# ScalarE's table sets, the last group of two attentions, and the order inside a delta-rule head

**Trace summary.** One profiled execution on the slowest core, in us unless ns is written; L12 is line 12 of the kernel. 1 busy time (PEld: TensorE's weight loads), 2 busy tenths in 40 slices (PEclk: granted clock), 3 DMA queues, 4 the chain that ended last, 5 costly groups with the idle time before them and its releaser, 6 DMA issues.

```text
span 1570.3 us, 24780 instructions
## 1 busy us (share of the span) xinstructions
PE 1462.8 (93%) x9948; PEld 964.3 (61%) x9948; DVE 569.0 (36%) x1245; ACT 417.5 (27%) x894; POOL 108.9 (7%) x127
## 2 busy tenths in 40 slices
PE   6998999999898799999799999999999769999998
PEld 3554777776665577777477777778765454333333
DVE  2233322233233232222346555665552341111124
ACT  3222321221222322211233344443431311111112
POOL 2000000000000000000030222112210000000001
PEclk9999999999999799999899999999999979999999
DMA  8332444442511344443442033321331359999960
GB/s 281 107 120 101 167 157 141 141 140 89 194 75 60 128 134 160 160 145 122 129 126 82 18 94 95 96 70 28 122 121 54 158 202 398 416 420 420 419 274 27
DMA packets 114409, 250.93 MB, mean 160 GB/s; under 512 B 5088, under 2 KB 83040, under 8 KB 101904
## 3 DMA queue, kind: packets, MB, share of 16 engines
q1 hardware_dynamic: 113568, 247.34, 43.8%
q0 software_dynamic: 752, 2.29, 0.5%
HBM read 244.34 MB, written 1.08 MB: 156 GB/s over the span
## 4 chain that ended last, share of the span: by engine, by line
PE 83%; ACT 6%; DVE 6%; issue 2%; DMA 2%; SPq 0%; DVEq 0%; POOL 0%
PE wb L885 19%; PE acc L904 10%; PE wb L1289 7%; PE wb L783 6%; PE wb L1006 5%; PE acc L861 4%; PE wb L1326 4%; PE wb L1075 4%; PE acc L1312 4%; PE wb L1011 3%; PE acc L1128 2%; PE acc L1135 2%; PE acc L1403 2%; PE wb L786 1%; PE wb L1273 1%
## 5 line engine op out<-in xcount | busy, mean ns | idle before, releaser
L885 PE MATMUL wb<-hT,W 128*128 128x256 f32 x1408 | 308.0, 379 | 0.6 <-DVE hT L1827 0.6
L885 PEld LDWEIGHTS wb<-hT,W 128*128 128x128 f32 x1408 | 267.4, 190 | 45.1 <-issue 9.6
L904 PE MATMUL acc<-W,work 128*128 128x512 f32 x352 | 154.8, 592 | 2.1 <-DVE work L1915 2.1
L1006 PE MATMUL wb<-hT,W 128*128 128x256 f32 x512 | 126.3, 393 | 2.6 <-DMA W<-in_gdn_w_in_dram 2.6
L904 PEld LDWEIGHTS acc<-W,work 128*128 128x128 f32 x352 | 66.7, 190 | 78.4 <-issue 77.3
L1289 PE MATMUL wb<-W,work 128*64 128x512 f32 x512 | 112.7, 592 | 0.0
L1503 ACT ACTIVATE work<-work,cols 128x256 f32<-128x256 f32 x88 | 48.0, 592 | 218.5 <-DVE work L1895 218.3
L1006 PEld LDWEIGHTS wb<-hT,W 128*128 128x128 f32 x512 | 94.5, 193 | 16.4 <-DMA W<-in_gdn_w_in_dram 3.0
L783 PE MATMUL wb<-W,hT 128*128 128x384 f32 x256 | 90.7, 505 | 11.3 <-DMA W<-in_att_heads_dram 11.3
L1895 DVE TENSOR_TENSOR work<-wb,work 128x512 f32<-128x512 f32 x44 | 30.4, 691 | 166.2 <-PE wb L885 156.1
L1289 PEld LDWEIGHTS wb<-W,work 128*64 128x64 f32 x512 | 37.1, 137 | 72.0 <-issue 71.9
(11 more groups left out here) (347 smaller groups left out, 2089.7 us busy)
## 6 DMA issues: line engine op xcount, KB each, us to landing
W<-in_experts_gate_up_dram SPq DMA_DIRECT2D x64, 1024.0 KB, 11.2
W<-in_w_up_dram SPq DMA_DIRECT2D x44, 1024.0 KB, 7.6
W<-in_w_down_dram SPq DMA_DIRECT2D x22, 1024.0 KB, 5.0
W<-in_gdn_w_in_dram SPq DMA_DIRECT2D x16, 1024.0 KB, 9.4
wide<-in_experts_down_dram SPq DMA_DIRECT2D x16, 1024.0 KB, 12.0
work<-in_experts_down_dram SPq DMA_DIRECT2D x16, 1024.0 KB, 12.1
W<-in_att_heads_dram SPq DMA_DIRECT2D x24, 512.0 KB, 6.5
W<-in_gdn_w_in_dram SPq DMA_DIRECT2D x16, 512.0 KB, 5.3
```

Source lines behind the costliest of these rows:

```text
L885: ins = pe.matmul(wb[:, bank, half * T:(half + 1) * T], w[:, kt, f * P:(f + 1) * P], hT[:, kt, :], start=kt == 0, stop=kt == KT - 1)
L904: ins = pe.matmul(all_acc[2 * t + n], aT[:, s, f, t * P:(t + 1) * P], w_down(s)[:, f, n * 512:(n + 1) * 512], start=False, stop=False, ski ...
L1006: ins = pe.matmul(wb[:, tile // 2, tile % 2 * T:(tile % 2 + 1) * T], w[:, k, tile % 2 * P:(tile % 2 + 1) * P], hT[:, k, :], start=k == 0, ...
```

**Old kernel.**

| | before |
|---|---|
| median of 3 runs | 1573.6 us |
| the profiled execution: its time, its span | 1572.14 us, 1570.3 us |
| granted TensorE clock, mean | 0.975 |
| busy: TensorE, VectorE, ScalarE, GpSimd | 1462.8 (93%), 569.0 (36%), 417.5 (27%), 108.9 us (7%) |
| chain that ended last: TensorE, ScalarE, VectorE | 83%, 6%, 6% |
| table loads on ScalarE | 71, 1.28 us each |
| experts (1284 to 1525): TensorE busy | 239.22 of 241 us, clock 1.00 |
| end of attention 1, FFN 1's start (500 to 538): TensorE busy | 25.17 of 38 us, clock 0.73 |

**Reference program.**

```python
# layer 0: 16 heads of 64, causal (one block of 256 keys); layer 1: 4 key/value heads, window 128, a sink per head
q = partial_rope(heads(rmsnorm(x, attn_norm[l]) @ w_q), cos, sin)      # k likewise, 16 of 64 columns turned
m = maximum(max(logits), sink); e = exp(logits - m)
p = e / (sum(e) + exp(sink - m))                                       # the sink in layer 1 only
x = x + (p @ v) @ w_o
u = conv_b + sum(conv_w[j] * shift(rmsnorm(x) @ w_up, j)); gate, val = split(u)
x = x + (silu(gate) * val) @ w_down
x = rmsnorm(x, final_norm)                                             # after both layers

# second block: 8 key heads of 128, two value heads each, forward and reversed in time, chunks of 64 tokens
q, k, v = split(silu(dwconv(x @ w_qkv, 5 taps))); q, k = l2norm(q), l2norm(k)
g = -exp(a_log) * softplus(a + dt_bias); beta = sigmoid(b)
lhs = eye + (beta k) k^T * decay * (1 - eye)                           # unit lower triangular
u = solve(lhs, beta v); w = solve(lhs, beta k exp(gc))
o = q_dec S + attn (u - w S);  S = S * g_last + k_dec^T (u - w S)      # chunk after chunk
x = layernorm(2**0.25 * x + (rms(o_fwd + o_bwd) * norm_w * silu(z)) @ w_out)
x = layernorm(2**0.25 * x + moe(x)); x = x + sigmoid(x @ w_gate) * (p @ w_proj)
```

**Modification.** Attention 1's key columns stand in the weights once (384 columns, three loads of 512 KB as in attention 0), and the keys are brought into both partition halves by two products with the identity per token tile. In both attentions the last group but one leaves its output projection to the last group (`last_body`), which turns its heads first, scores its pairs (two in attention 1, in separate banks and with buffers of their own), then does the older output, and only then turns the probabilities; ScalarE and VectorE take both pairs in order. The final norm goes by token tile. In the delta rule seven chunks instead of eight run early, the last chunk moves behind the norms' product, the turn of the values behind the state product (on ScalarE its copy out behind `Sst`), and the first head's `ztanh` ahead of its `norms`.

```diff
-        AW = 448
+        AW = 384
...
-            att.append(Stage(f"att{l}", n, 3 + l, 1, counts, att[0] if l else None))
+            att.append(Stage(f"att{l}", n, 3, 1, counts, att[0] if l else None))
...
-            return view(s, KT * 448, (l + 1, D))
+            return view(s, KT * 384, (l + 1, D))
...
-                            ins = pe.matmul(wb[:, t, 256:448], hkT[:, k, tok], w[:, k, 256:448],
+                            ins = pe.matmul(wb[:, t, 256:384], hkT[:, k, tok], w[:, k, 256:384],
...
-                        ins = pe.transpose(wb[:, 3, t * P:(t + 1) * P], st[:, s, t, kcol:kcol + P], ident)
+                        if l == 0:
+                            ins = pe.transpose(wb[:, 3, t * P:(t + 1) * P], st[:, s, t, kcol:kcol + P], ident)
+                        else:
+                            for h in range(2):
+                                ins = pe.matmul(wb[h * HD:(h + 1) * HD, 3, t * P:(t + 1) * P],
+                                                st[:, s, t, kcol:kcol + HD], ident, start=True, stop=True)
                     ins.then_inc(g.heads_transposed, 1)
+
...
+                def score(p, at):
+                    for lo, hi in ((0, P), (P, 3 * P)):
+                        for h in range(2):
+                            rw = slice(h * HD, (h + 1) * HD)
+                            ins = pe.matmul(wb[:, at + h, lo:hi], qT[rw, p, lo:lo + P], kT[rw, 0:hi - lo],
+                                            start=True, stop=True)
...
+                def turn_probs(m, at, pr):
+                    pe.wait_ge(g.normed, g.before["normed"] + 4 * (m + 1))
+                    for h in range(2):
+                        pe.transpose(wb[:, at + h, 0:P], pr[:, h, 0:P], ident)
+                        pe.transpose(wb[:, at + h, P:2 * P], pr[:, h, 129:257], ident)
+                        ins = pe.transpose(wb[:, at + h, 2 * P:3 * P], pr[:, h, 257:385], ident)
+                    ins.then_inc(g.probs_transposed, 1)
...
+                def attend(m, s, at, pt):
+                    pe.wait_ge(g.pt_ready_act, g.before["pt_ready_act"] + m + 1)
+                    pe.wait_ge(g.pt_ready_dve, g.before["pt_ready_dve"] + m + 1)
...
+                def output(s, parts, last=False):
+                    for t, f in parts:
+                        for n in range(2):
+                            ins = pe.matmul(all_acc[2 * t + n], oT[:, f, t * P:(t + 1) * P],
+                                            w_o(l, s)[:, f, n * 512:(n + 1) * 512],
+                                            start=False, stop=False, skip_group_check=True)
+                        if last and (t, f) == (0, g.pairs - 1):
+                            ins.then_inc(s_acc, 1)
+                    return ins
...
+                    if isinstance(i, int) and i == g.n - 2:
+                        return
...
+                def last_body(i, s):
+                    before = output_parts()
+                    turn_heads(i, s)
+                    g.back_loaded(pe, i - 1, 1 - s)
+                    if g.pairs > 1:
+                        output(1 - s, before[:1])
+                        before = before[1:]
+                    pe.wait_ge(g.qT_ready, g.before["qT_ready"] + i + 1)
+                    pe.wait_ge(g.kT_ready, g.before["kT_ready"] + i + 1)
+                    score(0, 2)
+                    if g.pairs > 1:
+                        score(1, 0)
+                    output(1 - s, before).then_inc(g.used, 1)
+                    turn_probs(g.pairs * i, 2, PR)
+                    if g.pairs > 1:
+                        turn_probs(g.pairs * i + 1, 0, PR1)
+                    attend(g.pairs * i, s, 2, PT)
+                    if g.pairs > 1:
+                        attend(g.pairs * i + 1, s, 0, PT1)
+                    g.back_loaded(pe, i, s)
+                    for f in range(g.pairs):
+                        pe.wait_ge(g.oT_ready, g.before["oT_ready"] + g.pairs * i + f + 1)
+                        if f == 0:
+                            output(s, [(0, 0)], last=True)
+                    output(s, output_parts()[1:], last=True).then_inc(g.used, 1)
...
+                for t in range(TT):
+                    pe.wait_ge(s_xres, 2 * need - 1 + t)
+                    for b in range(4):
...
-                early = 8
+                early = 7
...
-                    fill(len(chunks), 1)
+                    fill(1, 1)
...
                     if more:
                         norms(i + 1)
+                        fill(len(chunks), 0)
...
                     if more:
                         decay_sums(i + 1)
-                        turn_values(i + 1)
...
+                    if more:
+                        turn_values(i + 1)
...
-                        fill_early(4, 0)
+                        fill_early(3, 0)
...
+                    act.preload_act_table_set("trig_and_small")
...
-                act.activation(root_of_eps[:], const("eps"), ACT.Sqrt)
+                act.preload_act_table_set("sqrt_and_others")
...
+                    if l and not more:
+                        m = g.pairs * i
+                        exps(m, SM, PR, nm, rs)
+                        exps(m + 1, SM1, PR1, nm1, rs1)
+                        probs(m, 2, PT)
+                        probs(m + 1, 0, PT1)
+                        act.wait_ge(g.used, g.before["used"] + i)
+                        attended(m, 0, 2)
+                        attended(m + 1, 1, 0)
+                        return
...
+                act.preload_act_table_set("natural_log_exp_and_others")
...
                         ztanh(i + 1)
+                        act.preload_act_table_set("natural_log_exp_and_others")
                         norms(i + 1)
-                        values(i + 1, 1 - s)
                     act.wait_ge(gd.s, i + 1)
                     act.activation(Sst[:].rearrange("p d v c -> p (d v c)"), acc[:, 1, :], ACT.Copy)\
                         .then_inc(gd.sev, 1)
                     if more:
+                        values(i + 1, 1 - s)
...
+                    if i < GH - 2:
+                        act.preload_act_table_set("exp_and_others")
+                act.preload_act_table_set("exp_and_others")
                 for step in (1, 3, 2, 4, 5):
                     front(0, 0, step)
+                ztanh(0)
+                act.preload_act_table_set("natural_log_exp_and_others")
                 norms(0)
-                ztanh(0)
                 values(0, 0)
                 decays(0)
                 keys(0, 0)
                 first_inverse(0)
+                act.preload_act_table_set("exp_and_others")
...
+                    if l and not more:
+                        m = g.pairs * i
+                        maxima(m, 2, SM, nm)
+                        maxima(m + 1, 0, SM1, nm1)
+                        normed(m, PR, rs, rr)
+                        normed(m + 1, PR1, rs1, rr1)
+                        probs(m, 2, PT)
+                        probs(m + 1, 0, PT1)
+                        return
...
+            def add_and_final_norm(c, g):
                 for t in range(TT):
-                    dve.scalar_tensor_tensor(xres[:, t, :], xres[:, t, :], rstd[:, t:t + 1], gain[:], ALU.mult,
-                                             ALU.mult).then_inc(s_xres, 1)
+                    if t == 0:
+                        dve.wait_ge(s_acc, c + 1)
+                    else:
+                        dve.wait_ge(g.used, g.before["used"] + g.n)
+                    dve.tensor_tensor(xres[:, t, :].rearrange("p (n c) -> p n c", n=2), acc[:, 2 * t:2 * t + 2, :],
+                                      xres[:, t, :].rearrange("p (n c) -> p n c", n=2), ALU.add)\
+                        .then_inc(s_xres, 1)
+                    if t:
+                        dve.wait_ge(s_xres, 2 * c + 1)
+                        dve.scalar_tensor_tensor(xres[:, 0, :], xres[:, 0, :], rstd[:, 0:1], gain[:], ALU.mult,
+                                                 ALU.mult).then_inc(s_xres, 1)
+                    dve.wait_ge(s_sum, 2 * c + 3 + t)
+                    dve.tensor_scalar(ss[:, t:t + 1], ss[:, t:t + 1], 1.0 / D, EPS, ALU.mult, ALU.add)\
+                        .then_inc(s_ms, 1)
+                    dve.wait_ge(s_root, c + 2 + t)
+                    link(dve.reciprocal(rstd[:, t:t + 1], rstd[:, t:t + 1]))
+                dve.scalar_tensor_tensor(xres[:, 1, :], xres[:, 1, :], rstd[:, 1:2], gain[:], ALU.mult,
+                                         ALU.mult).then_inc(s_xres, 1)
...
-    heads = _np.concatenate([q, kv[:, :, 0], kv[:, :, 0], kv[:, :, 1]], 3)
-    rows["att1_heads"] = heads.transpose(2, 1, 0, 3).reshape(4, P, KT * 448)
+    heads = _np.concatenate([q, kv[:, :, 0], kv[:, :, 1]], 3)
+    rows["att1_heads"] = heads.transpose(2, 1, 0, 3).reshape(4, P, KT * 384)
```

More of the change, by code:

```diff
@@ L201, in build @@
         wide.again()
+        SM1 = wide.take(2, 386)
+        PR1 = wide.take(2, 386)
+        nm1 = wide.take(2, 2)
```

(33 more changed lines are left out.)

124 lines of the change are left out of this document (54 added, 70 removed).

**Forecast.** TensorE was taken to bound the long stages, with idling and half clock at the joints. Terms summed to -31.1 us from the profiled 1572.14, giving 1541.0 profiled and 1542.5 as median; range 1534 to 1556.

**Effect.** The edit saved 1.7% of the run time.

The changed kernel takes 1546.47 us (median of 4 runs, 1545.05 to 1547.13), the kernel before beside it 1573.46 (1572.2 to 1573.93): ratio 0.9827, 95% interval 0.9812 to 0.9841, 27.0 us less. Forecast were 1542.5, between 1534 and 1556. The profiled execution took 1545.05, the shortest of the four.

What follows compares the result with a forecast made beforehand.

Steps and rivals of the forecast that it cites:

- Last group of attention 1: End of attention 1: new order fills the softmax wait, serial VectorE becomes the bound, residual add earlier; -13.4 us.
- The sign that I had named: Attention 1's add less than 11 us earlier against the stage's start would show serial VectorE costlier than 2.41 a pair.
- Last group of attention 0: End of attention 0: earlier head transposes, older output hidden in the softmax wait, clock kept up; -3.5 us.
- Rival 2: Clock falls at both attentions' ends and the delta rule's tail: 2.2, some 2 and 2.2 us; 1549, chance 0.15.
- Loop groups of attention 1: Attention 1's three loop groups: keys by four products for two transposes, up to 0.4 us a group; +0.9 us.
- Start of attention 1, final norm, and the weight loads put at nothing: Attention 1's smaller first load and projection, -2.6 us; final norm 0, waiting for weights; FFN weight loads land in time.
- The delta rule's heads: Delta-rule loop: TensorE's wait for ScalarE's copy of the state product shrinks; -1.0 us a head, -7.0 for 7 heads.
- Joint and tail: Delta rule: one chunk more in the last but one head, +0.8 us; tail's wait and slow clock go, -6.3 us.
- Rival 1: Delta-rule loop gives nothing: hand-placed load ahead of Ln costs twice its row, or automatic loads stay; 1549.5, chance 0.15.
- Rival 3: Delta-rule heads: the matrices' swap through DMA lands late beside the weight loads, making it slower; 1575 or more, chance 0.04.
- Rival 4: Delta-rule loop: all waits go, 2.4 us a head; 1533, chance 0.05.

Runs made afterwards that it cites:

- zero_work: The changed kernel with eight products of zeros in TensorE's pause ahead of the last group's head transposes, in both attentions; 1543.28 us.
- chunk_back: The changed kernel with the delta rule's last z chunk put back ahead of the second half of the corner; 1542.68 us.
- order_back: The changed kernel with the order inside a delta-rule head undone (early chunks, last chunk, turn of the values), table loads left as changed; 1546.59 us.
- mix_back: The changed kernel with four output-projection parts instead of three at the end of the last but one delta-rule head; 1549.26 us.
- loads_back: The changed kernel with four table loads a head in the delta rule's loop instead of two, order left as changed; 1565.97 us.

**Why the prediction was right, and where it was not.**

The sum of -31.1 was 4.2 too large, and 3.4 of that are the last groups of the two attentions. That attention 0 came within 0.9 of its term is in part the luck of this execution.

- **Last group of attention 1, -13.4 for -10.9 (wrong step).** From rope's end to the add I had built 500.2 to 517.4, 17.2 us; it took 496.62 to 517.05, 20.4. From the scores on, the build holds: 503.9 to 517.4 is 13.5, and 13.65 were measured, VectorE taking the pairs in turn at 2.4 a pair. Nearly all of the 3.2, 3.1, lies between rope and scores, which I built at 3.7 and which took 6.8. I had looked for the fall of the clock between the older output and the prob transposes, and took 0.9 for it. But the older output that the change took away had stood right ahead of the head transposes; where it had been there was now a pause of 2.78, and the transposes, the output part and the scores ran at half clock. zero_work gave 2.7 back with work of no use. The sign that I had named, the add less than 11 us earlier against the stage's start, is on the line: 11.2 against the start of the first projection, 9.4 against the first head transposes. Its reason, VectorE costlier than 2.41 a pair, is not what happened.
- **Last group of attention 0, -3.5 for -2.6.** The same hole, 2.41: the scores ended no earlier than before, which is the 0.9 that I had counted for the earlier transposes. The 3.0 behind the prob transposes came nearly in full, 7.85 to 5.05 us; in the five executions that took 13.63 to 13.97 from rope to add, the older output, built as 3.6 and hidden, took 5.31 to 6.12 at a lower clock and reached past the softmax. Rival 2 named the mechanism, and about its size in attention 1 (2, where 2.7 came back); in attention 0 zero_work gave 0.8 back for its 2.2, and in the tail the clock stayed at 1.00 (1211 to 1217). Its pauses were those between the softmax's steps; neither it nor the forecast looked at the pause that the moved output leaves.
- **Loop groups of attention 1, +0.9 for +1.5.** The sign and the reason held, and the size was short: the keys' products cost about the dear end of 0.4 a group (0.37); the other 0.4 in all is not traced to one cause.
- **Start of attention 1, final norm, and the weight loads put at nothing.** -2.6 for -2.7; 0 for +0.3. The first up projections of both FFNs wait for no weights, as forecast.
- **The delta rule's heads, -1.0 each.** Measured 0.99. The chain that I built had the copy wait for VectorE's chain and not for the loads, and so it was. In the build the moved chunk costs 0.86 and the early chunk given up gives 0.86 back; chunk_back (0.84) and order_back (nothing in sum) bear that out. Which edit gives the rest, the prediction left open, and the experiments say: the tables alone; the order cancels itself. The step from the built 0.7 to 1.0 was put on other short waits, and one did go: that for VectorE at L1135, 1.7 us in five heads of the kernel before, is not in the list of the changed kernel. The bound was mis-sized: I put 57 us to a head, and heads are 49.7 apart, so the idle time was 2.1 a head and not 2.4.
- **Joint and tail, +0.8 and -6.3.** With the seventh head's -1.0 they are -6.5. From that head's state to the layernorm 80.96 us were measured for 87.47, which is -6.5, and mix_back shows the part that moved (1.71).
- **Rival 1** (a load costs twice its row) is refuted: 33 loads of 1.28, Ln 0.01 behind the load. In loads_back the load of 893.19 stands right behind the tanh, and nothing lies between it and Ln either. The Trainium skill, page "ScalarE: Activation LUTs", section "What ACT_TABLE_LOAD costs", has a drain of about 1.38 us with each switch; by that, as an estimate from the page, two loads more a head hold ScalarE for 5.3 us. The rows of loads_back have no such time between tanh, load and Ln, and its heads are 2.0 further apart: the measurement decides, and here a load costs its row.
- **Rival 3:** the first level, which needs the swap, waited for it in the first head alone, 0.22 (1.93 in zero_work), so it did not hold.
- **Rival 4:** did not hold for this change. The listed waits of a head can nearly all go, but by undoing a part of it: chunk_back leaves 0.25.

**What to carry to other kernels.**

When work is moved into a wait, look also at the place that it leaves: a pause there can put the clock down and cost a part of what the filled wait gave, and work of no use on an engine that would stand idle can fill it. Where several edits to an order come together, undo them one at a time: here two were worth 0.8 a head and a third took it away. An edit on an engine off the path is worth what the first wait behind it allows, so the final norm gave nothing ahead of a transfer that was late.

**What the runs showed of the hardware that was not expected.**

Behind 2.78 us of idling the granted clock was 0.57 over 6.64 us; with products of zeros in that pause it was 1.00 over the same 28 records, so here work that computes nothing kept the clock up. And the same code behind a pause of 2.4 us took 12.41 to 13.97 us in seven executions, while with the pause filled four executions agree within 0.01 (11.62 and 11.63): the spread came with the pause.
